# Weight units as four strips of 4 KB rows in place of 16 KB rows

**Profile.** How to read it: one execution, slowest core, us unless ns; L and a number is a source line. 1 busy time by engine, 2 the same in 40 slices (tenths; PEclk the granted TensorE clock), 3 DMA queues, 4 the chain that set the end, 5 groups by cost and what they waited for, 6 DMA issues and landing times. The chain is left out here.

```text
span 766.1 us, 7558 instructions; the slowest of 8 cores (760.2 to 766.1 us)
## 1 busy us (share of the span) xinstructions
PE 684.2 (89%) x2820; PEld 404.4 (53%) x2820; DVE 635.9 (83%) x676; ACT 570.9 (75%) x661; POOL 2.5 (0%) x10
## 2 busy tenths in 40 slices
PE   1999999999999998999988979797979798978995
PEld 1656654534545555555655545454545455554663
DVE  2777889679889988898999797978887888887987
ACT  2867999765888777988878676777777776767984
POOL 0000000000000000000000000000000000000000
PEclk9999999999999999999999999999999999999887
DMA  8999999999999999999999999999999999999991
GB/s 252 334 340 344 338 343 337 342 337 342 337 341 341 341 342 345 330 340 345 342 340 342 343 342 338 343 341 338 344 341 342 342 342 344 344 346 337 341 312 39
DMA packets 19444, 253.10 MB, mean 330 GB/s; under 512 B 2228, under 2 KB 2228, under 8 KB 3408
## 3 DMA queue, kind: packets, MB, share of 16 engines
q1 hardware_dynamic: 19120, 251.93, 96.7%
q10 hardware_dynamic: 144, 0.34, 0.3%
q0 software_dynamic: 144, 0.36, 0.1%
HBM read 252.09 MB, written 0.52 MB: 330 GB/s over the span
## 5 line engine op out<-in xcount | busy, mean ns | idle before, releaser
L945 DVE TENSOR_TENSOR low<-raw,hi 128x2048 fp32r<-128x2048 f32 (+1 forms) x229 | 513.7, 2268 | 95.0 <-ACT hi L635 93.4
L635 ACT ACTIVATE hi<-raw 128x2048 fp32r<-128x2048 f32 (+1 forms) x229 | 426.3, 1894 | 91.7 <-DMA raw<-w_up 43.0
L394 PE MATMUL ps<-hi,x_hi 128*66 128x512 f32 x352 | 143.0, 406 | 0.3 <-ACT hi L635 0.2
L396 PE MATMUL ps<-hi,x_lo 128*66 128x512 f32 x352 | 141.9, 403 | 0.0
L394 PE MATMUL ps<-low,x_hi 128*66 128x512 f32 x352 | 97.7, 400 | 4.4 <-DVE low L945 4.3
L394 PE MATMUL ps<-hi,xg_hi 128*66 128x512 f32 (+1 forms) x224 | 90.5, 404 | 5.2 <-ACT hi L635 4.9
L396 PE MATMUL ps<-hi,xg_lo 128*66 128x512 f32 (+1 forms) x224 | 89.0, 397 | 0.0
L540 PE MATMUL ps<-low,f_st 128*128 128x512 f32 x176 | 52.7, 422 | 33.4 <-DVE low L945 33.2
L394 PEld LDWEIGHTS ps<-low,x_hi 128*66 128x66 f32 x352 | 47.7, 139 | 42.8 <-DVE low L945 11.4
L394 PE MATMUL ps<-low,xg_hi 128*66 128x512 f32 (+1 forms) x224 | 62.4, 400 | 6.9 <-DVE low L945 6.4
L394 PEld LDWEIGHTS ps<-hi,x_hi 128*66 128x66 f32 x352 | 49.3, 140 | 34.9 <-issue 3.2
(11 more groups left out here) (144 smaller groups left out, 513.1 us busy)
## 6 DMA issues: line engine op xcount, KB each, us to landing
raw<-w_up SPq DMA_DIRECT2D x44, 2048.0 KB, 21.1
raw<-w_in SPq DMA_DIRECT2D x28, 2048.0 KB, 22.2
raw<-w_down SPq DMA_DIRECT2D x22, 2048.0 KB, 21.1
raw<-w_o SPq DMA_DIRECT2D x8, 2048.0 KB, 17.3
raw<-w_ple_gate SPq DMA_DIRECT2D x12, 1024.0 KB, 19.9
raw<-w_b_out SPq DMA_DIRECT2D x4, 2048.0 KB, 19.1
raw<-w_a_out SPq DMA_DIRECT2D x4, 2048.0 KB, 16.7
raw<-w_ple SPq DMA_DIRECT2D x1, 2048.0 KB, 20.1
```

The lines of the kernel that those rows point to most:

```text
L394: mm = pe.matmul(o, x_hi[:, first + k, 0:rows], cols, start=is_hi and first + k == 0, stop=not is_hi and first + k == chunks - 1)
L396: pe.matmul(o, x_lo[:, first + k, 0:rows], cols, start=False, stop=False)
L635: f(hi[:, q % HI_SLOTS, i * n:(i + 1) * n], raw[:, u % RAW_SLOTS, h * HALF + i * n:h * HALF + (i + 1) * n], ACT.Copy).then_inc(hi_ready, 1)
L945: dve.tensor_tensor(low[:, u % RAW_SLOTS, part], raw[:, u % RAW_SLOTS, part], as_f32(hi[:, q % HI_SLOTS, i * n:(i + 1) * n]), ALU.subtract ...
```

**Timings so far.**

| what | value |
|---|---|
| time, median of 3 | 765.53 us |
| profiled execution, span of the slowest core | 766.1 us |
| spans of the 8 cores | 760.2 to 766.1 us |
| TensorE (PE) busy | 684.2 us (89%) |
| VectorE (DVE) busy | 635.9 us (83%) |
| ScalarE (ACT) busy | 570.9 us (75%) |
| weight queue: packets, bytes | 19120, 251.93 MB |
| HBM read over the span | 330 GB/s a core |

**Reference program.**

```python
h = rmsnorm(x, mix_pre_g)
a_in, b_in, gates = jnp.split(h @ w_in, [2 * D_CONV, 2 * D_CONV + D_POOL], axis=-1)
...                                             # conv branch a, pooling branch b
y_a = a @ w_a_out
y_b = (mixed * pool_scale) @ w_b_out
g_a, g_b = jnp.split(jax.nn.sigmoid(gates), 2, axis=-1)
x = x + rmsnorm((g_a * y_a + g_b * y_b) @ w_o, mix_post_g)
up = causal_depthwise_conv(rmsnorm(x, ffn_pre_g) @ w_up, conv_f_w, conv_f_b)
u_gate, u_val = jnp.split(up, 2, axis=-1)
x = x + rmsnorm((gelu(u_gate) * u_val) @ w_down, ffn_post_g)
x = x + rmsnorm((p[i] @ w_ple) * jax.nn.sigmoid(x @ w_ple_gate), ple_post_g)
```

**Patch.** Each unit is laid out as four strips, each of 128 rows of 4 KB (1024 floats), one strip after the other. One transfer still reads a unit and puts the same floats into the same places, with four rows of 4 KB for each partition, 512 KB apart in HBM. The pieces of `w_ple_gate` become two strips or one strip, each contiguous in HBM. `pool_w` is left as it was.

```diff
+STRIP = 1024
+STRIPS = UNIT // STRIP
...
                 for i in at:
                     src = src[i]
+                dst, src = raw[:, s].rearrange("p (c f) -> p c f", f=STRIP), src.rearrange("c p f -> p c f")
                 if u in PIECES:
-                    n = UNIT // PIECES[u]
+                    n = STRIPS // PIECES[u]
                     for i in range(PIECES[u]):
                         part = slice(i * n, (i + 1) * n)
-                        sp.dma_start(raw[:, s, part], src[:, part]).then_inc(piece_in[u][i], 16)
+                        sp.dma_start(dst[:, part], src[:, part]).then_inc(piece_in[u][i], 16)
                     continue
-                sp.dma_start(raw[:, s], src).then_inc(raw_in[s], 16)
+                sp.dma_start(dst, src).then_inc(raw_in[s], 16)
...
+    def in_strips(a):
+
+        return np.ascontiguousarray(a.reshape(*a.shape[:-1], STRIPS, STRIP).swapaxes(-3, -2))
...
     for name in ("w_in", "w_o", "w_up", "w_ple_gate"):
-        shared[name] = columns_first(given[name], 8)
+        shared[name] = in_strips(columns_first(given[name], 8))
     for name in ("w_a_out", "w_b_out"):
-        shared[name] = columns_first(given[name], HC)[:, 0]
+        shared[name] = in_strips(columns_first(given[name], HC)[:, 0])
     for name in ("w_down", "w_ple"):
         a = given[name].reshape(-1, 2, P, D).transpose(0, 2, 1, 3)
-        shared[name] = np.ascontiguousarray(a).reshape(-1, P, UNIT)
+        shared[name] = in_strips(np.ascontiguousarray(a).reshape(-1, P, UNIT))
```

**After the run.** The edit cost 2.8% of the run time.

The changed kernel takes 789.83 us, median of 4 (786.67 to 799.28), against 765.45 us beside it. The ratio, 1.0282 with a 95% interval of [1.0249, 1.0315], leaves out the execution of 799.28 us, in which TensorE was granted less clock on four cores (0.83 and 0.87, means of its two levels, 1.2 and 2.4 GHz); the change makes the kernel slower by 2.8%. The profiled execution spans 788.9 us on its slowest core, 780.1 to 788.9 us over the eight.

The account below looks back on a forecast made before the run. The prediction took the weight stream to bound the kernel. Its one term, the rate with 4 KB rows against 341 GB/s, gave 0 to 20 us more, less a possible address gain: 768 us, range 748 to 800.

Parts of the forecast that it names:

- The weight stream sets the time: Whole kernel: weight transfers near 341 GB/s bound about 740 us of the span; the 20 us behind the last transfer stay.
- No byte less, and one term, the rate with 4 KB rows: Weight queue: same bytes in about four times the packets, so only the rate against 341 GB/s counts.
- The cost of a packet: DMA engines: a fixed cost for each packet of at most 4 ns, giving 0 to 3%, 0 to 20 us.
- The lean to slower: Whole kernel: little change, 768 us; chances slower 0.41, faster 0.33, within 0.2% 0.26.
- The 1% that the stretch could tell: Stretch at 720 us, 8 KB rows: 342 GB/s against 341 for 16 KB, taken as exact within 1%.
- The slow 4 us at the end of the stream: Last unit, 4 KB rows 16 KB apart: 285 and 250 GB/s, set aside as stream end with gaps the strips lack.
- Addresses, taken for a gain of 1 to 2% at most: Weight reads: neighbouring engines read neighbouring 4 KB rows, a gain of 1 to 2% at most, 750 to 758 us.
- More issuing time on an idle engine costs nothing: Issue of weight transfers: the extra issuing time lies on an idle engine and adds no term to the sum.

**Why the prediction had the direction right and the size wrong.**

- **The weight stream sets the time: right.** It was to act on some 740 us of the span and leave the tail alone. The DMA engines stay at a share of 1.00 before and after, and the two last waits of the chain, for `w_down` and `w_ple_gate`, begin 20.6 and 20.5 us later than before, out of 22.8 us by which the span grew.
- **No byte less, and one term, the rate with 4 KB rows: right.** 251.93 MB in 63664 packets instead of 19120; the rate fell from 342 to 333 GB/s in the stretch from 400 to 700 us.
- **The cost of a packet: the step that failed.** The prediction saw that rows of 8 KB in the last matrix kept 342 GB/s in a stretch of 10 us, allowed 1% of error, and called that "at most 4 ns" a packet. That is 1% of one 8 KB packet, but 16 KB in two such packets has just one further packet, which can hide the whole 1%, 8 ns of 769. Three further packets in 4 KB rows then allow 23 ns, 3.0%. The 0 to 3% and 0 to 20 us that the prediction gives do not follow from its 4 ns, which make 12 ns, 1.6% or 11.5 us; so it is in part luck that they reach up to what was measured. Of them it took nearly the lower end as likeliest: 768 us, 2.5 us more than before, where the kernel took 789.83 us, some 24 us more by the medians and 21.6 us by the ratio. The lean to slower was weak (0.41, against 0.33 for faster), so the direction is no proof of the reading. The measured size: on one chip rows of 16, 8 and 2 KB streamed 344, 341 and 319 GB/s, and in the runs of the result 4 KB rows streamed 333 against 342, which is 7 to 9 ns for each further packet.
- **The 1% that the stretch could tell: too small.** The 10 us that the prediction read, with hardly anything but rows of 8 KB in the stream, show 335 to 345 GB/s over the eight cores of the kernel before. The lowest and the highest of them, cores 5 and 2:

```profile
720.00:730.00 10.00, 10.00 (x42) 8.27 (x41) 9.87 (x7) 8.45 (x7) 0.00 (x0) 0.88 0.99 335
```

```profile
720.00:730.00 10.00, 9.92 (x44) 7.82 (x43) 9.89 (x6) 8.79 (x7) 0.00 (x0) 1.00 0.99 345
```

- **The slow 4 us at the end of the stream, set aside: rightly, but better evidence lay beside them.** The last unit before the change came in rows of 4 KB, and two stretches of 2 us showed 285 and 250 GB/s. They are no rate of 4 KB rows: packets of 8 KB were still in them, and made most of the bytes in the first. Read packet by packet, the 512 rows of 4 KB in that trace take 195 ns on average on the slowest core, as those of the change do (196), and most often 159 ns; four of those are 25 ns more than the 611 ns of a 16 KB packet, 3% of 769 ns. The cost could have been read before the change.
- **Addresses, taken for a gain of 1 to 2% at most: no gain, and no loss.** Rows of 4 KB laid one behind the other streamed 331 GB/s, strips 516 KB apart 332, strips read one by one 330, and the change 333.
- **More issuing time on an idle engine costs nothing: right as far as the stream goes.** A typical issue took 0.37 us after the change instead of 0.33, and some took microseconds, but the DMA engines did not run dry: the share is 1.00 in both.

The main cause of the loss: the change turns each 16 KB packet into four of 4 KB, and each further packet takes about 8 ns of a DMA engine that has no idle time. The 63664 - 19120 = 44,544 further packets are 2,784 for each of 16 engines; the 21.6 us of the ratio make 7.8 ns of each. With rows of 2 KB it is 56.9 us over 6,592 packets an engine, 8.6 ns. The packets' own times show the same: most often 611 ns for 16 KB, 309 for 8 KB, 159 for 4 KB and 84 for 2 KB, so that four of 4 KB take 25 ns more than one of 16 KB, 8 ns for each further one.

The Trainium skill (DMA: Bandwidth & Descriptors, Why small descriptors are slow (HBM only)) names a fixed overhead of about 3 cycles a packet beside 32 bytes a cycle. By that, an estimate, four packets of 4 KB would take 4 x 131 = 524 cycles where one of 16 KB takes 515, a loss of 1.7%, and rows of 2 KB one of 4.1%. The traces agree on the sign and on the growth with the packets; measured are 2.7% (342 to 333 GB/s) and 7.8% (344 to 319), 1.6 and 1.9 times that, and the measurement decides.

Open stays what a packet spends its fixed 8 ns on; the waiting above a packet's commonest time does not explain them, as it stays near 150 ns for 16 KB with rows of 16, 8 and 4 KB. All runs had all eight cores reading. Rows of 8 KB cost only 2.8 us (0.36%), 3 ns for each of their 896 further packets an engine, where the rates of the stretch and the packets' own times give 7. By the medians of the eight cores in the two traces the last weights were asked for 4.7 us later (722.3 and 726.9 us), 5 ns a packet, and the spans grew by 3.7 us; so a part was made up behind that, and the rest stays open.

**What to carry to other kernels.**

Where the DMA queue is never idle, the row length is a term of the time: count the packets an engine gets, and price each further one, here at about 8 ns against 769 ns for 16 KB. To bound a cost for each packet from a stretch with other rows, take the uncertainty from how such stretches scatter over the cores, and divide it by the packets that were added, not by those that are there; or read the times of single packets, if the trace holds some of both lengths. Keep the longest contiguous rows that the destination allows; 8 KB was within 0.4% of 16 KB, 4 KB was not.

**What was not expected.**

- Rows of 4 KB and 2 KB, long as they are, cost 2.8% and 7.5% of the whole kernel.
- A distance of exactly 512 KB between the rows that an engine reads in turn cost nothing: 333 GB/s, and 332 with 516 KB.
- With more packets the issuing itself can stall. The transfers of `raw` by what issues them, kernel after (duration in ns, min/median/max):

```profile
L356 SPq DMA_DIRECT2D raw<-w_in x28: 367/368/8414, 1.7 to 198.9; - x28
```

The same before:

```profile
L352 SPq DMA_DIRECT2D raw<-w_in x28: 327/328/1178, 1.7 to 197.7; - x28
```

One issue took 8.4 us where the longest of `w_in` before took 1.2 us, as if it waited for room in the queue; with the engines always busy it cost the stream nothing that shows. With rows of 2 KB a long issue was the rule; on its slowest core:

```profile
L356 SPq DMA_DIRECT2D raw<-w_up x44: 368/6134/8264, 292.2 to 681.9; - x44
```

The shortest still took 0.37 us, and the engines stayed busy (a share of 1.02). Waiting for room fits that, but no run here tests it.
